# One fused stage from output projection to router, and a slot list read as columns, in a one-core trunk step

### What is the reference?

```
x  = x + g1 * (mixed @ w_out)                       # output projection, gated residual
h2 = rms_norm(x, norm2) * (1 + sc2) + sh2           # second norm
scores = sigmoid(h2 @ w_router)                     # 16 experts in 4 groups of 4
sel    = scores + b_router
group  = argmax over groups of the sum of the 2 largest sel
top2   = the 2 largest sel in that group, gates = scores / their sum
out    = sum over the 2 experts of gate * (silu(h2 @ w_gate) * (h2 @ w_up)) @ w_down
x  = x + g2 * out, then a final rms_norm
```

### What does the change do?

The three stages output projection, second norm and router become one. Three banks (`O_BANKS`) hold halves of the projection. Per tile t the lists now read: PE multiplies the first half of `w_out`, turns `mix` of tile t+1, turns the second norm's output of tile t-1, does two of eight steps of the second half (`FIRST_K`), makes the logits of tile t-1 with the turned tile as the stationary side and `wr` (16 columns) as the moving one, and finishes the second half. DVE makes a scale and the norm (`norm`, in two halves of 512 columns) tile by tile, right behind the tile's residual (`add_out`). DVE's `place(0)` waits for PE's `positions(0)`. Ranks, gates and slots are made in three batches (`BATCHES`: tiles 0 to 5, 6 and 7, 8) in the functions `pick` and `place`; the two counting matmuls go into one sum with the picks of earlier tiles kept by DVE in `cum_both`. POOL scatters a batch when it is placed. The rows of h2 are stored by SP. The ids sit in the list as integers from the start. The first expert's gate and up weights are loaded early in the stage, its down weights when the last residual is done.

In the expert stage the slot list is read straight into columns: `info[p, j]` is the pair of row p of tile j, so each 8-byte pair is a piece of its own. The first pair of experts' entries come first. Overflow chunks (none run) reuse other semaphores.

```diff
 (output projection, norm and router: PE)
+                turn(0)
+                for t in range(NT):
+                    pe.wait_ge(o_cp, t + 1)
...
+                    for half in range(2):
+                        if 2 * t + half >= O_BANKS:
+                            pe.wait_ge(o_add, 2 * t + half - O_BANKS + 1)
+                        if half == 0:
+                            out(t, 0, 0, KD)
+                            if t + 1 < NT:
+                                turn(t + 1)
+                            if t:
+                                turn_h2(t - 1, 0)
+                                turn_h2(t - 1, 1)
+                        else:
+                            out(t, 1, 0, FIRST_K)
+                            if t == 1:
+                                pe.wait_ge(wr_in, 16)
+                                pe.wait_ge(r_in, 80)
+                            if t:
+                                logits(t - 1)
+                            if t == NT - 1:
+                                positions(0)
+                            out(t, 1, FIRST_K, KD)
+                positions(1)
+                turn_h2(NT - 1, 0)
+                turn_h2(NT - 1, 1)
+                logits(NT - 1)
+                positions(2)
 (ACT)
+                copy_mix(0)
+                for t in range(NT):
+                    if t + 1 < NT:
+                        copy_mix(t + 1)
+                    if t:
+                        copy_h2(t - 1)
+                    for b in range(2):
+                        if t == BATCHES[b][1]:
+                            exps(b)
+                    act.wait_ge(o_add, 2 * t + 2)
+                    nc.scalar.activation(sq_junk, x1[:, t, :], ACT.Square, accum_out=ss2[:, t:t + 1]).then_inc(sq2, 1)
+                    act.wait_ge(mean2, t + 1)
+                    nc.scalar.activation(y2[:, t:t + 1], ss2[:, t:t + 1], ACT.Sqrt).then_inc(guess2, 1)
...
+                nc.scalar.activation(sq_junk[:, 0:1], ident[:, 0:1], ACT.Exp, scale=-1.0)
+                copy_h2(NT - 1)
+                exps(2)
 (POOL)
+                for b, (t0, t1) in enumerate(BATCHES):
...
+                    pool.wait_ge(gate_rdy, b + 1)
+                    pool.wait_ge(slot_rdy, 2 * (b + 1))
+                    for t in range(t0, t1):
+                        for n in range(2):
+                            pool.indirect_dma_start(slot_info, ..., slot_src[:, n, t, :], None)
 (DVE)
+                norm_gate(0)
+                norm_gate(1)
+                dve.wait_ge(o_in, 16)
+                dve.wait_ge(ox_in, 16 * NT)
+                dve.wait_ge(n2_rows_in, 32)
...
+                    add_out(t, 0)
+                    if t == NT - 1:
+                        pick(1)
+                    add_out(t, 1)
+                    norm(t)
+                    if t == 6:
+                        pick(0)
+                    if t == 7:
+                        place(0)
+                place(1)
+                pick(2)
+                place(2)
...
 (experts: SP; POOL, ACT and DVE wait for info_in and info_more, PE for neither)
-                sp.dma_start(info_rows[0:NE], bass.AP(slot_info.tensor, 0, [[2 * REGION, NE], [1, 2 * P]])).then_inc(info_in, 16)
...
+                def load_info(m0, m1, loaded):
+                    sp.dma_start(info[:, 2 * m0:2 * m1, :], bass.AP(slot_info.tensor, 4 * m0 * REGION, [[2, P], [2 * REGION, 2 * (m1 - m0)], [1, 2]])).then_inc(loaded, 16)
+                    for odd, rows, first in ((0, slice(0, EXTRA), NE), (1, slice(EXTRA, P), NE), (1, slice(0, EXTRA), NE + PAIRS)):
+                        sp.dma_start(info[rows, first + m0:first + m1, :], ...).then_inc(loaded, 16)
+                load_info(0, 1, info_in)
+                load_info(1, PAIRS, info_more)
                 load_gate_up(sp, w_odd, 1, gu_ld[1])
```

More of the change, by code:

```diff
@@ new lines, in program @@
+        sq_junk = ar.take([D])
+        assert ar.at <= wo_at
+        after_rows = mark_h + NT * D
+        moe_w = SB_COLUMNS - 2 * 3 * KD * DF
+        half_cols = 3 * KD * DF
+        halves = sb[:, moe_w:moe_w + 2 * half_cols].rearrange("p (s n) -> p s n", s=2)
+        w_even, w_odd = halves[:, 1, :], halves[:, 0, :]
+        assert wo_at + 2 * KD * BANK <= moe_w + half_cols and moe_w + half_cols + 2 * KD * DF <= ar.columns
+        ar.at = start_h + 2 * D
+        NEt = NT * NE
+        lg, sco, sel, rank, oh1, oh2, tmp, both, sl = (ar.take([NEt]) for _ in range(9))
@@ new lines, in logits @@
+                def logits(t):
+                    for b in range(2):
+                        if t == BATCHES[b][1]:
+                            pe.wait_ge(r_exp, b + 1)
+                    for k in range(KD):
+                        if k % 4 == 0:
+                            pe.wait_ge(h2_cp, 2 * t + k // 4 + 1)
+                        last = nc.tensor.matmul(bank(7)[:, t * NE:(t + 1) * NE], h2T[:, k, :], wr[:, k, :], start=(k == 0), stop=(k == KD - 1))
+                    last.then_inc(lg_mm, 1)
@@ new lines, in positions @@
+                def positions(b):
+                    t0, t1 = BATCHES[b]
+                    pe.wait_ge(both_rdy, b + 1)
+                    if b == 2:
+                        pe.wait_ge(slot_rdy, 2)
+                    out = bank(b % 2)[:, t0 * NE:t1 * NE]
+                    nc.tensor.matmul(out, ones, cum_both[:, t0:t1, :].rearrange("p t e -> p (t e)"), start=True, stop=False)
+                    nc.tensor.matmul(out, upper, both[:, t0 * NE:t1 * NE], start=False, stop=True).then_inc(pos_mm, 1)
@@ L1214, in _ @@
                 turn(0)
                 for t in range(NT):
-                    if t + 1 < NT:
-                        turn(t + 1)
                     pe.wait_ge(o_cp, t + 1)
-                    if t >= 2:
-                        pe.wait_ge(o_add, 2 * (t - 1))
+                    if t == 0:
+                        pe.wait_ge(wo_in[0], 16)
                     for half in range(2):
[L1222 to L1226, removed]
@@ L1229, in _ @@
+                positions(1)
[3 more added lines that the diff above has]
+                positions(2)
+                pe.wait_ge(o_add, 2 * NT - 1)
+                counts = bank(4 + (2 * NT - 2) % O_BANKS)[:, 0:NE]
+                nc.tensor.matmul(counts, ones, cum_both[:, NT - 1, :], start=True, stop=False)
+                nc.tensor.matmul(counts, ones, both[:, NEt - NE:NEt], start=False, stop=True).then_inc(cnt_mm, 1)
             @block.scalar
@@ L1230, in _, with copy_mix @@
             def _(act):
[L1231 to L1239, removed]
+                def copy_mix(t):
                     act.wait_ge(o_turned, t + 1)
                     if t >= 2:
-                        act.wait_ge(o_mm, t - 1)
+                        act.wait_ge(o_mm, 2 * (t - 1))
@@ L1249, in _ @@
[L1249 to L1252, removed]
+                        act.wait_ge(lg_mm, t)
+                    for half in range(2):
+                        act.wait_ge(h2_turned, 2 * t + half + 1)
+                        nc.scalar.activation(h2T[:, 4 * half:4 * half + 4, :], bank(2 + half).rearrange("p (k t) -> p k t", k=4), ACT.Copy).then_inc(h2_cp, 1)
@@ L1267, in _ @@
                 dve.wait_ge(ox_in, 16 * NT)
+                dve.wait_ge(n2_rows_in, 32)
+                st.add(v.memset(ones, 1.0))
                 for t in range(NT):
@@ L1270, in _ @@
                         norm_gate(t + 2)
[L1271 to L1277, removed]
```

455 lines of the change are left out of this document (222 added, 233 removed).

### What does the profiler show before the change?

The page is one execution under the profiler, slowest core; times in us unless marked ns, Lnnn a source line. Parts: engine busy times, 40 slices in busy tenths (PEclk is TensorE's granted clock), DMA queues, the critical chain, the costliest instruction groups (busy, mean ns, idle before and its releaser), DMA issues. The chain is left out here.

```text
span 1673.1 us, 16395 instructions
## 1 busy us (share of the span) xinstructions
PE 1438.4 (86%) x6629; PEld 973.9 (58%) x6629; DVE 500.3 (30%) x1145; ACT 301.5 (18%) x655; POOL 174.6 (10%) x141
## 2 busy tenths in 40 slices
PE   5798999999988999866779975199999999999940
PEld 1124555555568788755734432197877877977920
DVE  0242136011111666568922246011111111111108
ACT  0310000033001444432511111011111111011003
POOL 0004000000000110025100001401021110110110
PEclk9998999999998999968979987599999999999975
DMA  8767511110013221001060015367696586686424
GB/s 317 251 239 267 94 38 38 38 38 10 17 40 69 30 39 20 21 11 58 2 239 0 0 58 210 140 238 236 203 307 208 194 311 209 219 283 209 125 67 185
DMA packets 118864, 220.69 MB, mean 132 GB/s; under 512 B 37625, under 2 KB 47529, under 8 KB 118637
## 3 DMA queue, kind: packets, MB, share of 16 engines
q1 hardware_dynamic: 106243, 176.91, 32.0%
q0 software_dynamic: 11104, 37.92, 8.1%
q10 hardware_dynamic: 1440, 4.78, 0.8%
HBM read 188.95 MB, written 33.72 MB: 133 GB/s over the span
## 5 line engine op out<-in xcount | busy, mean ns | idle before, releaser
L1654 PEld LDWEIGHTS ps<-sb 128*128 128x128 f32 x2048 | 333.8, 189 | 6.2 <-issue 6.2
L1654 PE MATMUL ps<-sb 128*128 128x192 f32 x2048 | 337.4, 326 | 0.0
L479 PE MATMUL ps<-sb 128*128 128x512 f32 (+1 forms) x576 | 189.5, 491 | 1.9 <-PEq L308 1.9
L482 PE MATMUL ps<-sb 128*128 128x384 f32 (+1 forms) x576 | 173.1, 461 | 0.0
L479 PEld LDWEIGHTS ps<-sb 128*128 128x128 f32 x576 | 95.4, 192 | 96.8 <-issue 96.2
L482 PEld LDWEIGHTS ps<-sb 128*128 128x128 f32 x576 | 108.7, 189 | 63.2
L1225 PE MATMUL ps<-sb 128*128 128x512 f32 x288 | 127.5, 600 | 0.0
L1804 DVE TENSOR_TENSOR sb<-ps,sb 128x192 f32<-128x192 f32 x64 | 22.9, 358 | 316.3 <-ACT sb L1741 316.3
L1671 PE MATMUL ps<-sb 128*128 128x512 f32 x256 | 112.5, 592 | 0.0
L203 PE MATMUL ps<-sb 128*2 128x512 f32 x192 | 88.8, 618 | 25.8 <-DMA sb<-in_w_ada 17.3
L1596 POOL DMA_INDIRECT moe_sum<-sb x32 | 48.2, 1506 | 455.3 <-DVE sb L1813 370.0
(11 more groups left out here) (256 smaller groups left out, 1463.8 us busy)
## 6 DMA issues: line engine op xcount, KB each, us to landing
sb<-in_w_gate SPq DMA_DIRECT2D x16, 2048.0 KB, 8.4
sb<-in_w_up SPq DMA_DIRECT2D x16, 2048.0 KB, 14.0
sb<-in_w_down SPq DMA_DIRECT2D x32, 1024.0 KB, 10.7
sb<-in_w_ada SPq DMA_DIRECT2D x12, 2048.0 KB, 8.0
sb<-in_w_in SPq DMA_DIRECT2D x7, 1536.0 KB, 8.0
sb<-mod_rows SPq DMA_DIRECT2D x6, 1024.0 KB, 11.3
moe_sum<-sb POOLq DMA_DIRECT2D x12, 512.0 KB, 12.9
h_rows<-sb POOLq DMA_DIRECT2D x12, 512.0 KB, 7.3
```

Source lines behind the costliest of these rows:

```text
L479: last = nc.tensor.matmul(bank(i % 8)[0:m, 0:tn], w[:, k, b * m:(b + 1) * m], hT[:, k, t0:t0 + tn], start=(k == 0), stop=(k == KD - 1))
L482: last = nc.tensor.matmul(bank(i % 8)[:, 0:m], hT[:, k, t0:t0 + P], w[:, k, 0:m], start=(k == 0), stop=(k == KD - 1))
L1654: last = nc.tensor.matmul(bank(f % 2)[:, n * CAP:(n + 1) * CAP], gate_w(w_of[odd], n, k, f), xT[:, k, odd * CAP:(odd + 1) * CAP], start=(k ...
```

### How long did it take before?

| | us |
|---|---|
| median of 3 runs (lowest, highest) | 1674.33 (1672.66, 1676.68) |
| the profiled execution, its own time | 1674.84 |
| span of its trace | 1673.1 |
| PE busy, share of the span | 1438.4, 86% |
| DVE, ACT, POOL busy | 500.3, 301.5, 174.6 |
| mean granted clock of TensorE, of 1 | 0.927 |

### What did the forecast say?

Between PE-bound projection and experts it saw a chain with one engine working at a time. Stage end 24.4 us earlier and list 1.3 less, with 0.6 off for unseen handovers, gave 25 us: 1650, range 1641 to 1663.

### Did it help?

New time over old: 0.9822, so faster.

The changed kernel takes **1643.6 us**, median of 4 runs (1642.6 to 1644.3), against 1673.8 for the kernel before on the same chip (4 runs): ratio 0.9822, interval 0.9808 to 0.9836, or 30 us less. Forecast: 1650 in a range of 1641 to 1663. The execution profiled took 1644.27 us (span 1642.6), 30.57 less than the one of before.

The account below looks back on a forecast made before the run.

Parts of the forecast that it names:

- Start of the stage: Start of the merged projection, norm and router stage: forecast at 843.3 us, the same as before the change.
- Early part: Stage start to tile 2: PE waits for norm rows and tile 0's norm, then 6 us at half speed; tile 2 at 891.4.
- A tile: Steady tiles 2 to 7: 14.64 us before plus 1.03 transposes, 1.93 logits, 0.2 semaphores, giving 17.8 a tile; tile 8 at 998.5.
- The norm hides: Each tile's norm chain, halves ready at 5.6 and 7.0 us, fits behind 7.9 us of PE work; margins 2.3 and 1.4.
- The tail: From tile 8's start to stage end: last tile's chain, then DVE's overflow table, 45.9 us; POOL's scatters would give 44.6.
- List to gate matmul: First slot-list DMA to the experts' first gate matmul: 3.6 to gathers, 6.6 to land, 8.15 for turns; 18.4 instead of 19.68.
- PE's three turns stay 8.15: After the first gather lands, PE's three turns before the first gate matmul were taken to last 8.15 us as before.
- A: Tail: about 60 handovers at 0.1 us more each and 3 us more in `pick(0)` bring 9 us, 1659; chance 0.22.
- C: Tail: DVE locks POOL out, batch 0 scatters last 2.5 us each, tail 56 instead of 45.9, 1660; chance 0.04.
- Rival E: Slot list: 8-byte pieces at 100 ns each make gathers 16 us later, 1666; chance 0.06.
- Rival D: Shorter early stall without half speed (-3), first gather 2 us quicker, tail's small batches at 0.17 (-3): 1642; chance 0.14.
- Rival B: Norm does not hide: chain 12.5 us, PE stands 3.5 in each tile plus 3 from lower clock, 1695; chance 0.04.

Follow-up runs that it names:

- the first edit: Changed kernel with DVE's wait for the norm's two row loads moved behind the first two adds: 1636.8 us, ratio 0.9778 against the kernel before.

### Why was the prediction right, step by step?

The mechanism was as forecast: an end earlier by about what the scatters had taken alone, a norm that hides, a tail set by the last tile's chain on DVE. The time is 6.4 us below the forecast (5.5 between the profiled executions). The gate matmul starts 5.2 us ahead of the forecast place, made of 2.2 (start), -0.6 (early part), 3.3 (tiles), 1.0 (tail) and -0.7 (list). To the 5.5 then come the 0.6 that I had taken off the gain for unseen handovers, the experts' 0.9 the other way, and 0.5 in the final stage. One by one:

- **Start of the stage.** 2.2 us earlier than in the profile of before, within the spread of 6.5 us that kernels with the same code show there. A sum made from one execution can't know this; it is chance, and 2.2 of the 5.5.
- **Early part.** Forecast 48.1 (843.3 to 891.4), measured 48.7. The rows landed 28.3 us into the stage, not 26.7. DVE's chain from there to PE's next work took 7.8, not 8.4, and PE from there to tile 2 took 12.6, not 13.0. The price of the lower clock was right: the transposes and the four records took 5.7 us from start to start instead of 2.6, 3.1 more, where I had 3. So 1.6 too little and 1.0 too much nearly cancel. That this wait was needless so early, the prediction didn't say; the first edit took 6.6 us out.
- **A tile.** Forecast 17.8, measured 17.30, so 3.0 us over six tiles. The term was mis-sized by its reading: I added the busy time of 8 transposes, 1.03, where the row behind them starts 0.88 later, as the earlier trace rows show (942.79 to 943.67). The rows overlap, and a sum is made of starts. The base of 14.64 was taken so, from one turn to the next (942.79 to 957.43; the 957.6 beside it in the prediction is the end of the records). The logits took 1.70 by the same measure (900.18 to 901.88), not 1.93. These two are 0.4 of the 0.5; of the 0.2 for semaphores 0.1 was there. The remaining 0.3 of the 3.3 between 891.4 and 998.5 is my rounding up of tile 8's start.
- **The norm hides.** Right, with the margins as forecast: tile 1's first half is there at 895.35, 2.2 us ahead of its turn at 897.58 (forecast 2.3). The second half is there at 896.73, 1.3 ahead (forecast 1.4). One added Square is hidden in all tiles but the last two, four aren't in any.
- **The tail.** Forecast 45.9, measured 44.9. Link by link from the start of tile 8, forecast and measured: `place(0)` ends 14.2 and 13.7; last residual 21.6 and 21.2; normed 27.9 and 27.6; logits 32.1 and 32.0; `pick(2)` 36.3 and 35.9; slots 39.2 and 38.5; list 45.9 and 44.9. All are a little early, none by more than 1.0. The table as the later of two ends is right by 0.2 us only.
- **List to gate matmul.** Forecast 18.4, measured 19.1: 3.9 to the gather (3.6), 4.75 to land (6.6), 10.45 for the turns (8.15). That the sum is off by 0.7 only is luck: one term is 1.9 too long, another 2.3 too short. The step that failed is "PE's three turns stay 8.15": the second gather is waited for. I had asked how the small pieces and the weights delay the first gather, and not the ones behind it. The lower bound of 4.5 for a gather that shares nothing had no row; the nearest run has 4.59, with the weights held back and the small pieces still there.

Of the rivals, A (longer tail) and C (POOL locked out) did not come. Seventeen of the scatters took 0.96 to 1.08 us, most of them beside DVE's work, and the first 1.36. (Of the four beside DVE's work in the kernel before, the prediction gave the 1.03 of the first for all; they took 1.03, 1.01, 1.00 and 0.96.) The Trainium skill's page "SBUF — State Buffer", section "Who interferes with whom", has POOL starved of descriptors while DVE holds the port they share; here that could be at most the 0.4 us of one scatter. The same section has only some of DVE's instructions take that port. Whether those here took it is not shown, so the rule is neither shown nor refuted. The drain that the Trainium skill's page "ScalarE: Activation LUTs", section "What ACT_TABLE_LOAD costs", adds is not seen either: Square's read ends at 1015.98, the load starts at 1016.00, Sqrt at 1017.29. Rival E (slow pieces) is refuted by the gather that lands 4.75 behind its issue. Of rival D, the quicker gather came true (4.75 against 6.6) and was given back by the second; the half speed was there, against it. Rival B is real, but the margin that keeps it away was there.

Left open: 0.9 us more from the gate matmul to the final stage (537.8 against 536.9, and 537.2 to 538.5 in the kernels of the experiments), which was not followed up; why the time ahead of the stage differs by up to 6.5 us; and which stands bring the lower clock and which don't.

### What carries over to other kernels?

Make a sum of the starts of instructions in a trace, not of their busy times: on PE each group overlaps the next here, and 0.4 us in a tile became 2.3 us over six tiles. When work is merged into one pipeline, ask of each wait what behind it really needs the data: moving a few waits and changing the order of some loads, with no work removed, was worth 12 us here. A chain that hides has a margin, and past it PE's stands are not the whole price: with four more Squares 2.9 us of stands a tile brought 2.3 us of slower work with them, while a stand of 0.73 alone cost only itself.

### What did the runs show of the hardware that was not expected?

- Short stands can be followed by the lower clock: after 1.35 and 0.73 us, 0.66 us of work apart, four records took 3.22 us instead of 1.89. But one stand of 0.73 in the kernel with one more Square was followed by 1.89, and behind one of 1.89 in the changed kernel 8 transposes took 1.06 us, the time at full clock.
- Gathers issued by POOL and weights issued by SP compete at once: with the weights issued ahead, the first gather's rows are there 7.95 us behind its issue, with the gather ahead 4.75, and with them held back 4.59; the second is late by 3.50 if weights follow the first.
- The issue of one small table took SP 9.62 us, behind nine loads of x, two of the norm's rows and the router's weights, with the DMA engines busy all the time (share 1.03 from 855 to 868). It was 9.35 and 9.67 in two other kernels. What SP waits for there is not shown.
```profile
855.27 9.62 SPq L1250 DMA_DIRECT2D sb<-in_k_upper  x1
```
- Code that is the same, ahead of this stage, is up to 6.5 us apart by the time the stage starts (838.9 to 845.4).
